# Input projection on unnormalised activations, and a denser RWKV substitution ahead of the bonus

**Profiler page.** The page is one execution under the profiler, slowest core; times in us unless marked ns, Lnnn a source line. Parts: engine busy times, 40 slices in busy tenths (PEclk is TensorE's granted clock), DMA queues, the critical chain, the costliest instruction groups (busy, mean ns, idle before and its releaser), DMA issues.

```text
span 1783.0 us, 30211 instructions
## 1 busy us (share of the span) xinstructions
PE 1709.6 (96%) x11912; PEld 1298.8 (73%) x11912; DVE 1027.1 (58%) x1624; ACT 839.6 (47%) x1618; POOL 737.9 (41%) x534
## 2 busy tenths in 40 slices
PE   7999999998997988999999999999999999999997
PEld 4776666664575666778888767788888888888886
DVE  6543232334465766543340468978857765884788
ACT  5313323235342443631120356967566666756663
POOL 2211202010120111323433137868686785968772
PEclk9999999997898999999999999999999999999999
DMA  5101010000212114052110201111202022020202
GB/s 209 48 24 33 12 45 13 21 5 5 60 28 43 27 43 112 31 201 70 55 52 24 95 0 37 60 62 33 89 30 71 25 71 72 24 95 25 71 1 95
DMA packets 82261, 94.40 MB, mean 53 GB/s; under 512 B 53712, under 2 KB 56272, under 8 KB 82128
## 3 DMA queue, kind: packets, MB, share of 16 engines
q1 hardware_dynamic: 82128, 92.56, 16.8%
HBM read 82.57 MB, written 9.98 MB: 52 GB/s over the span
## 4 chain that ended last, share of the span: by engine, by line
PE 80%; DVE 10%; DMA 3%; ACT 3%; issue 2%; SPq 1%; DVEq 0%; ACTq 0%
PE PS L1685 35%; PE PS L958 12%; PE PS L1021 8%; PE PS L1122 3%; PE PS L1161 2%; PE PS L1140 2%; PE PS L1647 2%; PE PS L1625 1%; PE PS L1485 1%; PE PS L1500 1%; PE PS L1195 1%; PE PS L1198 1%; DMA xt_dram<-sc_s 1%; PE PS L1081 1%; PE PS L1329 1%
## 5 line engine op out<-in xcount | busy, mean ns | idle before, releaser
L1685 PE MATMUL PS<-memr,wsp 128*128 128x512 f32 x1500 | 363.7, 393 | 0.5 <-DVE memr L2817 0.5
L1685 PEld LDWEIGHTS PS<-memr,wsp 128*128 128x128 f32 x1500 | 283.0, 189 | 64.0 <-DVE memr L2817 2.1
L958 PE MATMUL PS<-xn,wsp 128*128 128x512 f32 x960 | 221.6, 392 | 6.5 <-DVE xn L2254 6.4
L958 PEld LDWEIGHTS PS<-xn,wsp 128*128 128x128 f32 x960 | 180.5, 189 | 47.5 <-DVE xn L2254 6.3
L923 POOL TENSOR_TENSOR wsp<-sa,wsp 128x512 fp32r<-128x512 f32 x104 | 142.4, 1371 | 121.1 <-ACT wsp L2131 121.0
L1685 PE MATMUL PS<-memr,wraw_r 128*128 128x512 f32 x732 | 177.8, 391 | 0.4 <-DVE memr L2817 0.4
L804 POOL CAST wsp<-wraw 128x1024 fp32r<-128x1024 f32 x32 | 34.4, 1074 | 341.9 <-PE PS L958 177.3
L1685 PEld LDWEIGHTS PS<-memr,wraw_r 128*128 128x128 f32 x732 | 137.3, 188 | 31.2 <-DVE memr L2817 1.2
L1021 PE MATMUL PS<-xn,wsp 128*128 128x512 f32 x576 | 149.9, 408 | 3.2 <-DVE proj L2303 3.1
L2817 DVE TENSOR_TENSOR memr<-PS,memr 128x512 fp32r<-128x512 f32 x185 | 126.1, 681 | 34.6 <-ACT PS L2156 34.6
L1021 PEld LDWEIGHTS PS<-xn,wsp 128*128 128x128 f32 x576 | 106.8, 192 | 40.9 <-issue 20.2
(11 more groups left out here) (371 smaller groups left out, 3276.7 us busy)
## 6 DMA issues: line engine op xcount, KB each, us to landing
sa<-in_weights_dram SPq DMA_DIRECT2D x36, 512.0 KB, 4.2
wraw<-in_weights_dram SPq DMA_DIRECT2D x32, 512.0 KB, 3.6
sa<-in_weights_dram SPq DMA_DIRECT2D x40, 256.0 KB, 2.7
H<-in_x_dram SPq DMA_DIRECT2D x16, 512.0 KB, 6.3
sbx<-in_weights_dram SPq DMA_DIRECT2D x32, 256.0 KB, 2.8
H<-in_weights_dram SPq DMA_DIRECT2D x8, 512.0 KB, 6.4
out_dram<-sbx SPq DMA_DIRECT2D x16, 256.0 KB, 2.1
a_dram<-H SPq DMA_DIRECT2D x16, 128.0 KB, 2.5
```

What stands on the lines that cost most here:

```text
L958: last = nc.tensor.matmul(PS[:, 2 * k + half, :], wsp[:, k, kt, a, :], src[:, at, b, HALF * half:HALF * half + HALF], start=(i == 0 and (a ...
L1685: last = nc.tensor.matmul(PS[:, bank_of(g), :], w[:, a, win(k)], x[:, b, :], start=(k == 0 and (a, b) == (0, 0)), stop=(k == ROWS - 1 and ...
```

**Timings so far.**

| what | us |
|---|---|
| median of three runs (1779.77 to 1782.89) | 1781.99 |
| profiled execution, its own time | 1784.83 |
| its span | 1783.0 |
| PE busy | 1709.6 (96%) |
| DVE, ACT, POOL busy | 1027.1, 839.6, 737.9 |

**Reference program.**

```
proj = rms_norm(h, mix_norm) @ w_in          # x * rsqrt(mean(x*x) + eps) * gain, per token
att  = mla_group(proj[..., :MLA_COLS], ...)
rw   = rwkv7_group(token_shift(proj[..., MLA_COLS:], mu), ...)   # z + (prev - z) * mu
y    = y + sum(r * k * r_k) * v              # the bonus, per head
```

**Change tried.** Two edits in one version.

1. The start and the evictions. TensorE's units use x * gain without the factor. SP loads the vectors first, weight tile 0 ahead of x tile 0 and weight tile 1 ahead of x tile 3. ScalarE makes the heads of x * gain straight from x, then squares tiles 0 to 4; GpSimd squares tiles 5 to 7 and adds these three, between the splits of weights 1 and 2; VectorE makes the rests and then adds five times. Units 0 and 1 stand ahead of the norm sum on TensorE, unit 2 goes into banks 6 and 7. The factor is written to `step` (its pattern of ones and zeros for the RWKV scan is made again after unit 15), and every eviction first multiplies by it: in place in PSUM for units 0 to 5; for units 6 to 15 into `tmp`, and that first instruction frees the bank. On VectorE the evictions of units 0 and 1 now stand behind the whole rotary chain. The position load waits additionally for the squares.
2. RWKV. SUBST runs rows 8 to 14 in places 28, 29, 30 in place of 29 to 33, the transpose in place 30 in place of 33, the bonus in 33 and 34 in place of 31 and 32. Each load of an attention output from DRAM goes behind the next pair's `inverse` in SP's queue, with a wait.

```diff
-SUBST = {26: (0, 1, 2, 3), 27: (4, 5, 6, 7), 29: (8,), 30: (9,), 31: (10, 11), 32: (12, 13), 33: (14,)}
-BONUS = 31
+SUBST = {26: (0, 1, 2, 3), 27: (4, 5, 6, 7), 28: (8, 9, 10, 11), 29: (12, 13), 30: (14,)}
+BONUS = 33
+FIRST_WEIGHTS = (0, 3)
+SQ_ACT = 5
...
-            return ((), (18, 19), (20, 21, 22), (24,), (), (26, 27), (29, 30, 31), (32, 33), ())[i - 9]
+            return ((), (18, 19), (20, 21, 22), (24,), (), (26, 27), (28, 29, 30), (33, 34), ())[i - 9]
...
+            sp.dma_start(vec[:, :], vecs).then_inc(vec_loaded, 16)
             for kt in range(KT):
+                if kt in FIRST_WEIGHTS:
+                    u = FIRST_WEIGHTS.index(kt)
+                    sp.dma_start(wraw[:, u, :], wall[U_IN + u]).then_inc(raw_loaded[u], 16)
                 sp.dma_start(H[:, kt, :], x_t[kt]).then_inc(x_loaded[kt], 16)
-            weights(U_IN, 4)
+            weights(U_IN + 2, 2)
...
             head_weights(0)
             sp.wait_ge(xn_ready, KT)
+            sp.wait_ge(sq_ready, KT)
+            sp.wait_ge(x_pool, KT - SQ_ACT)
             sp.dma_start(posi, pos.broadcast_to([P, S])).then_inc(pos_loaded, 16)
...
             for p in range(PAIRS):
                 if p < PAIRS - 1:
-                    sp.dma_start(o_places[p], o_dram[p]).then_inc(o_loaded, 16)
-                if p < PAIRS - 1:
                     blocks(p + 1)
                     inverse(p + 1)
+                    if p >= 1:
+                        sp.wait_ge(L_PE.sem, L_PE.at(f"tok{p - 1}_{NW - 1}", -1))
+                    sp.dma_start(o_places[p], o_dram[p]).then_inc(o_loaded, 16)
...
+            split_weights(U_IN, 2)
+            for kt in range(SQ_ACT, KT):
+                pool.wait_ge(x_loaded[kt], 16)
+                nc.gpsimd.tensor_tensor(x_squares(kt), H[:, kt, :], H[:, kt, :], ALU.mult).then_inc(x_pool, 1)
+            for kt in range(SQ_ACT + 1, KT):
+                pool.wait_ge(x_pool, KT - SQ_ACT + kt - SQ_ACT - 1)
+                nc.gpsimd.tensor_tensor(x_squares(SQ_ACT), x_squares(SQ_ACT), x_squares(kt), ALU.add).then_inc(x_pool, 1)
+            split_weights(U_IN + 2, 8)
...
-            for _ in range(12):
+            for _ in range(5):
                 keep_busy(6, HALF, step)
+            unit(0, 0, xn, split_ready(0))
+            unit(1, 1, xn, split_ready(0))
             pe.wait_ge(sq_added, KT)
             for half in range(2):
                 nc.tensor.matmul(PS[:, 4 + half, :], step[:, 1:2].broadcast_to([P, P]),
                                  ssum[:, HALF * half:HALF * half + HALF], start=True, stop=True).then_inc(x_summed, 1)
-            for _ in range(5):
-                keep_busy(6, HALF, step)
-            gemm(U_IN, 4, xn, split_ready(0))
+            unit(2, 0, xn, split_ready(0), bank=6)
+            unit(3, 1, xn, split_ready(0))
...
+            for kt in range(KT):
+                act.wait_ge(x_loaded[kt], 16)
+                nc.scalar.activation(xn[:, kt, 0, :], H[:, kt, :], ACT.Copy, scale=vec[:, V_MIX + kt:V_MIX + kt + 1]).then_inc(
+                    head_ready, 1)
+            for kt in range(SQ_ACT):
+                nc.scalar.activation(x_squares(kt), H[:, kt, :], ACT.Square).then_inc(sq_ready, 1)
...
+                nc.scalar.activation(step[:, HALF * half:HALF * half + HALF], PS[:, 4 + half, :], ACT.Exp,
+                                     scale=-0.5).then_inc(x_factor, 1)
-            heads(0)
...
+            for kt in range(KT):
+                dve.wait_ge(head_ready, kt + 1)
+                nc.vector.scalar_tensor_tensor(xn[:, kt, 1, :], H[:, kt, :], vec[:, V_MIX + kt:V_MIX + kt + 1],
+                                               xn[:, kt, 0, :].bitcast(F32), ALU.mult, ALU.subtract).then_inc(xn_ready, 1)
...
+                m = min(n, S - 1 - first)
+                if u < FILL:
+                    nc.vector.tensor_tensor(src[:, 0:n], src[:, 0:n], step[:, first:end], ALU.mult).then_inc(proj_scaled, 1)
+                    dve.wait_ge(proj_scaled, parts)
+                else:
+                    turn = 2 * (u - FILL) + (first == 0)
+                    if turn >= 2:
+                        dve.wait_ge(proj_made, turn - 1)
+                    scaled_part = tmp[:, 1, first:end]
+                    nc.vector.tensor_tensor(scaled_part, src[:, 0:n], step[:, first:end], ALU.mult).then_inc(freed, 1)
+                    dve.wait_ge(freed, u + 3 if first == 0 else u - 3)
+                    src = scaled_part
                 nc.vector.tensor_scalar(proj[:, t, first:end], src[:, 0:n], omu[:, t:t + 1], None,
                                         ALU.mult).then_inc(proj_part, 1)
...
-            first_unit(0)
             dve.wait_ge(pos_loaded, 16)
...
             mp(nc.vector.scalar_tensor_tensor(mT[1], mT[0], -1.0, mT[0], ALU.mult, ALU.max), "abs")
+            dve.wait_ge(x_factor, 2)
+            first_unit(0)
+            first_unit(1)
```

More of the change, by code:

```diff
@@ L512, in build @@
             ["kk", "t1p", "L", "na", "am", "k2", "nkk", "at", "b", "bt", "kt", "al0", "al1", "al2", "al3", "rk", "x0", "x1"]
-            + [x for place in SUBST for x in ([f"bv{place - BONUS}"] if place in (BONUS, BONUS + 1) else [])
-               + [y for j in SUBST[place] for y in (f"xm{j}", f"xa{j}")]] + ["xt"]))
+            + [y for place in SUBST for j in SUBST[place] for y in (f"xm{j}", f"xa{j}")] + ["xt", "bv0", "bv1"]))
         P_POOL = Steps(sem("prep_pool"), each(["rt", "kh", "bh"]))
@@ L875, in _ @@
                 if p == PAIRS - 2:
+                    pool.wait_ge(acc_free, U_OUT + 2)
+                    nc.gpsimd.memset(step[:, :], 1.0).then_inc(step_made, 1)
+                    pool.wait_ge(step_made, 2)
+                    nc.gpsimd.memset(step[:, 0:S:CH], 0.0).then_inc(step_made, 1)
                     for s in range(SLOTS):
@@ L948, in gemm, with unit @@
                         unit(2 * i + (u0 + k), k, src, ready)
-            def unit(u, k, src, ready, order=tuple((kt, kt) for kt in range(KT))):
+            def unit(u, k, src, ready, order=tuple((kt, kt) for kt in range(KT)), bank=None):
                 pe.wait_ge(w_split, u + 3)
-                pe.wait_ge(acc_free, u + 1)
+                if bank is None:
+                    pe.wait_ge(acc_free, u + 1)
+                    bank = 2 * k
                 for i, (kt, at) in enumerate(order):
@@ L958, in unit @@
                             last = nc.tensor.matmul(
-                                PS[:, 2 * k + half, :], wsp[:, k, kt, a, :],
+                                PS[:, bank + half, :], wsp[:, k, kt, a, :],
                                 src[:, at, b, HALF * half:HALF * half + HALF],
@@ L2255, in rest @@
                                             ALU.subtract).then_inc(xn_ready, 1)
[L2257 removed]
+                dve.wait_ge(nb_ready, n)
                 for kt in range(KT):
@@ L2266, in scale_and_split @@
                 rest(KT - 1)
-            for kt in range(KT):
-                dve.wait_ge(sq_ready, kt + 1)
-                if kt == 0:
-                    nc.vector.tensor_copy(ssum[:, :], tmp[:, 0, :]).then_inc(sq_added, 1)
-                else:
-                    dve.wait_ge(sq_added, kt)
-                    nc.vector.tensor_tensor(ssum[:, :], ssum[:, :], tmp[:, kt % 2, :], ALU.add).then_inc(sq_added, 1)
             dve.wait_ge(vec_loaded, 16)
@@ L2301, in evict @@
                 dve.wait_ge(proj_part, parts)
-                m = min(n, S - 1 - first)
+                if u >= FILL and turn:
+                    dve.wait_ge(proj_made, turn)
                 nc.vector.scalar_tensor_tensor(proj[:, t, first + 1:first + 1 + m], src[:, 0:m], vec[:, V_MU + t:V_MU + t + 1],
-                                               proj[:, t, first + 1:first + 1 + m], ALU.mult, ALU.add).then_inc(freed, 1)
+                                               proj[:, t, first + 1:first + 1 + m], ALU.mult, ALU.add).then_inc(
+                    freed if u < FILL else proj_made, 1)
             def evict_half(u, half):
@@ L2510, in prep @@
                         r(nc.vector.tensor_tensor(below, below, part, ALU.add), f"xa{j}")
-                if s == 33:
+                if s == max(SUBST):
                     own(f"xa{BLK - 2}")
                     r(nc.vector.tensor_copy(bXT, bX.rearrange("p i n -> p n i")), "xt")
+                if s in (BONUS, BONUS + 1):
+                    k = s - BONUS
+                    r_at(P_PE, f"rk{k}_{n}")
+                    if k == 0 and n == 0:
+                        m_at(M_PE, f"qp{MLA_HEADS - 1}")
+                    r(nc.vector.tensor_tensor(rBV[n][:, halves(k)], PS[:, 7, :], v_[:, halves(k)], ALU.mult), f"bv{k}")
             def post(m, s):
```

60 lines of the change are left out of this document (29 added, 31 removed).

**Effect.** New time over old: 0.9945, so faster.

The changed kernel takes 1771.4 us in the median of six executions (1768.1 to 1776.3). The kernel before, run beside it, takes 1782.4 (1779.2 to 1784.5). The ratio is 0.9945 with an interval from 0.9931 to 0.9958: 11.0 us faster where 6.5 were forecast, inside the range.

What follows compares the result with a forecast made beforehand. TensorE was taken as the bound (80% of the chain), idle or slow at the start and in the RWKV loop. Gains 0.6 + 2.0 - 4.3 + 8.2 = 6.5 gave 1778.3, or 1775.5 for the median; range 1765 to 1786.

Steps and rivals of the forecast that it cites:

- Part 1, rests and turns: Start: VectorE's rests of x alternate with GpSimd's instructions, 3.0 us apart, ending at 28.4; unit 2 done at 53.4.
- Part 1, from the norm sum to unit 3: Start: unit 3 waits for positions, rotary chain and evictions until 63.3, ends at 75.8 against 76.4; gain 0.6 us.
- landing 3.4: 46.9 ... 55.7 ... 63.3 ... 75.8: Start: positions land at 46.9, rotary chain ends 55.7, two evictions end 63.3, unit 3 ends 75.8 us.
- My upper bound for it, 80: Unit 3's latest end, in us, if unit 0 also runs at half clock and GpSimd operations take 2.3.
- Part 2, the fillers: Attention stretch: filler evictions free bank 7 after one instruction, removing most of TensorE's 3.1 us wait; gain 2.0 us.
- rival B: Heads 0 to 5: evictions held by weight splits starve the exponentials; +12 us, 1787.5; chance 13%.
- Part 3, pair 0: Pair 0: second bonus product waits about 4.0 us for VectorE, less 0.74 from the load; loss 4.3 us with clock.
- its 1.0 for the clock: Pair 0: 1.0 us of the 4.3 loss, charged for a lower clock after a 3 us stall.
- Part 4, the loops: Pairs 1 to 3: inverse waits of 9.2 go, 2.0 of clock returns, denser block costs 3.0; gain 8.2 us.
- Rival C: Loops: denser block delays the state by its full 3.8 per pair; no measurable change, 1783.9 or 1780; chance 20%.

Runs made afterwards that it cites:

- the run with the filled gap: Changed kernel plus fourteen unused products of `step` with itself behind unit 2 on TensorE: 1770.1 us, ratio 0.9933.
- the bonus at 31: Changed kernel with the bonus at places 31 and 32 instead of 33 and 34, dense substitution kept: 1772.2 us, ratio 0.9937.
- the bonus in two places: Changed kernel with pair 0's two bonus products in different places, 33 and 34, instead of both in one: 1772.2 us, ratio 0.9950.
- early evictions and ScalarE's squares: Changed kernel with position load ahead of head weights, evictions of units 0 and 1 mid rotary chain, all eight squares on ScalarE: 1750.7 us, ratio 0.9828.
- the run with early positions: Changed kernel with the position load issued ahead of the head weights, which wait for the norm sum: 1762.0 us, ratio 0.9889.

**Why the prediction was right, point by point.**

**Part 1, rests and turns: right.** Forecast: rests 3.0 us apart, ending at 28.4, unit 1 at 40.7, norm sum to 42.5, unit 2 at 53.4. Measured: 2.83 apart, 28.3, 40.7, 42.6, 53.5. The lead that this gave was lost at unit 3's bank, as the prediction also said. The rule of the Trainium skill ("SBUF — State Buffer", section "SBUF: two separate sides"), an exclusive lock for the whole instruction, agrees with the run without GpSimd's squares: 13.5 us for eight rests instead of 20.5.

**Part 1, from the norm sum to unit 3: wrong by 5.6 us.** The step that failed is "landing 3.4: 46.9 ... 55.7 ... 63.3 ... 75.8". Three terms of it were too small. The positions landed 5.5 us after their issue, not 3.4: the earlier trace rows had them without the two head-weight loads right ahead, and the first chain instruction came at 49.1 instead of 46.9. The chain took 10.7 us instead of 8.8: two of its instructions met GpSimd's split of unit 4 and took 2.7 us more than alone (1.94 for 1.22, 2.71 for 0.69), and I had allowed 0.9. Unit 3 took 14.0 instead of 12.5: the gap was 14.0 us, not 9.9, and more than half of the unit ran at a low clock. So the start costs 5.0 us in this execution (4.4 in the mean) where a gain of 0.6 was forecast. My upper bound for it, 80, was too low as well: the last product starts later than that in five of the six executions (80.3 to 81.4; 79.4 in the sixth). The wait and the path were right, its length was not.

**Part 2, the fillers: right in cause, too small.** Forecast 2.0, at most 3.1; measured 6.8 between the two profiled executions, 5.4 in the means. The waits for bank 7 went entirely, 3.1. The rest is the clock, on which I had put no price. Between 90 and 270 us before lost 3.4 us to it (0.83 from 90 to 100, 0.66 from 210 to 215 with no gap in TensorE's work ahead of it); the new RWKV part on the old start lost as much in another place (0.66 from 90 to 100, 1.00 from 210 to 215). With the new evictions it was 1.00 in after and in the run with the filled gap (306.5 both). From 90 to 150 us it was 0.97 in the old RWKV part on the new start, the bonus at 31 and the bonus in two places (308.0 to 308.1), and 0.94 in after's second execution (309.7). So 306.5, 3.1 of waits and 3.4 of clock make the 313 of before. How much of the clock's part is the change's and how much is chance, two executions with the old evictions don't show. That the held evictions cost nothing is right: TensorE waited for no exponential there (rival B).

**Part 3, pair 0: right.** The wait of 3 us on the second bonus product came (3.09), and no DMA wait. The loss was 1.9 in the two profiled executions and 5.2 in the means, against 4.3. The clock's scatter is as large as that (last section). Two executions had nearly the same clock all through the stretch (0.89, 0.85, 0.98 and 0.89, 0.86, 0.98 in its three parts): the old RWKV part on the new start, 94.6 us, and the new one with early evictions and ScalarE's squares, 97.2. That is 2.6 us for the work and its waits alone, against the 3.3 of the forecast without its 1.0 for the clock.

**Part 4, the loops: right in cause; the size lies in the scatter.** Forecast 8.2. Measured 14.0 between the two profiled executions, 6.7 against the second execution of the old loops, 10.8 in the means. The waits removed were 9.2 in before and 7.9 in the other old execution, as computed; the denser block cost 2.2 in waits where 3.0 were charged. What the 14.0 has beyond it is an execution of before in which the loops were 7.3 us longer than when they ran again, with a clock of 0.94 against 0.97. Rival C is out.

That the sum came out near is luck, for its errors cancel. In the means: 5.0 too hopeful at the start and 0.9 in pair 0, 3.4 too careful in the fillers and 2.6 in the loops; these four stretches give 6.6 where 6.5 were forecast. What the medians have beyond that, 4.4, is 1.6 in the rest, whose work is the same, and 2.8 that these runs don't settle; both are inside the scatter.

**What to carry to other kernels.**

When a sum is moved behind work, look at everything that was queued behind that sum: here an independent load stood behind two loads that wait for it, and moving it ahead gave 9.4 us, nearly as much as the whole change (11.0). When work is handed to GpSimd to relieve an engine, price the two-input VectorE instructions that run beside it; eight of them took 7 us more. Where an eviction's first instruction copies to SBUF, let it free the bank, because every later one can be held behind GpSimd; here this order was worth 21 us. Whether scaling in PSUM would do as well was not run.

**What the runs showed that was not expected.**

VectorE's instructions with one SBUF input and an SBUF output are held as well: 2.71 and 2.78 us for 0.69 beside a GpSimd subtraction. The evictions that read PSUM and ran beside a split were not. DVE and POOL of the run with early positions:

```profile
54.59 1.22 DVE L2332 TENSOR_TENSOR PS<-PS,step 128x1024 f32<-128x1024 f32 x1
55.85 1.28 DVE L2342 TENSOR_SCALAR proj<-PS,omu 128x1024 f32<-128x1024 f32 x1
...
54.78 2.35 POOL L818 TENSOR_TENSOR wsp<-wraw,wsp 128x1024 fp32r<-128x1024 f32 x1
```

Both take what they take alone, and so does the split. And TensorE's clock has a scatter of its own. In the 30 us behind the fillers, whose TensorE code is the same in every kernel here, it was 0.89 in two executions (after with the old RWKV part; early evictions with ScalarE's squares) and 0.71 and 0.64 in two others (before; the new RWKV part on the old start); TensorE was busy 23.8 us of the 30 at the former and 27.0 and 27.8 at the latter. The kernel after alone had 0.78 and 0.70 in its two executions, and its pair 0 took 100.1 and 104.0 us. A difference of 4 us in that stretch between two single traces shows nothing.
